# Differential attention with values and turns of older rounds placed behind the scores, exponentials and mix of the new one

## The chip, the cores and the metric

The kernel runs on 1 core of one Trainium2 chip. The metric is device time in microseconds (us) of one execution. A run is one execution; the profile is of another execution of the same program, with its own time.

## The reference, cut to what matters

The program is two decoder blocks in float32, one after the other, each of two layers, on 512 tokens ("latents") of width 1024; the second block also carries 256 context tokens. Each layer of the second block has, beside a gated recurrence and a Fourier mix, differential attention: four heads, two score maps for each head, 32 features in a map, 64 value features.

```python
def diff_softmax_attend(q, keys, vals, lam):
    s = jnp.einsum('bqhmd,bkhmd->bhmqk', q, keys).astype(jnp.float32) * (DA_QK ** -0.5)
    p = jax.nn.softmax(s, axis=-1)
    w = p[:, :, 0] - lam * p[:, :, 1]
    return jnp.einsum('bhqk,bkhv->bqhv', w.astype(vals.dtype), vals)
```

Latents attend to 768 keys (latents and context), context tokens to the 256 of the context. In the last layer only latents have queries. The result goes through a norm with a gain.

## The kernel before, in words

The program is a list of steps, `plan`, made once by generators. Each engine walks the whole list and issues its own part of every step, in the list's order, and waits on semaphores for what others have made. So the order of the list is the order of the instructions on each of the five engines; nothing is reordered later. TensorE is PE, VectorE DVE, ScalarE ACT, GpSimd POOL, and SP issues the transfers of weights.

Weight products are made of three float32r matmuls (`products`, L703): weights and activations are split into a high and a low part. A `Prepare` step loads one slab of weights, ACT writes its high part (`w_hi`), POOL the low part (`w_lo`). `project` (L574) yields the matmuls of a slab in two halves of 24 matmuls (12 with one span of tokens); what empties the banks of one job stands in the piece of the next.

Differential attention is in `diff_attention` (L2237). A round is one "pair": 128 queries of one head (a chunk `c` of two heads, a tile `i`, a half `par`), both maps. There are 24 rounds in the first layer of the second block (2 chunks, 4 latent and 2 context tiles, 2 heads) and 16 in the last. A round's work, in its own order:

1. `DiffScores`: PE makes the scores of both maps (L2403, 4 matmuls, 8 in the trace, since float32 takes two passes); DVE takes the negative maximum of each map (L2424).
2. `DiffExp`: ACT makes both exponentials with their sums (L2440), each freeing the two banks of its map; DVE makes the reciprocals and the factor of the second map (L2455, L2457); ACT scales the first map in place (L2444).
3. `DiffMix`: DVE adds the second map times its factor (L2466). This makes the weights `w`.
4. `DiffTurn`: PE transposes the six 128x128 blocks in two groups of three (L2475), each group into one bank, and ACT and DVE copy one group each to `b_pt` (L186, L762).
5. `DiffValues`, once for two rounds (two heads): 24 matmuls with the values (L2489), then one copy to `b_y`, on ACT or DVE by turns (`copy_out`, L739). After the last tile of a chunk comes `SubNorm` (L2521): ACT squares, PE sums, ACT takes the root, DVE scales.

In the trace all ACT instructions carry L186, so they are told apart by the tile they write: `b_p` exponentials and scaling, `b_pt` turn copies, `b_y` value copies.

`attention()` (L2330) is a pipeline written out by hand. Step s of it yields, in this order: values of round s-3, turn of s-2, exponentials of s-1, scores of s, mix of s-1. `weave` (L270) puts pieces of the projections of the recurrence (`rec.project(0)`, 14 pieces) between the steps: 14/24 of a piece for each step in the first layer, 14/16 in the last, so a step has one half job of projections behind it or none. Below these are called filled and unfilled steps. By that count the first layer has ten unfilled steps among its 24 rounds, the last has two among 16 (the first and the ninth).

There are eight PSUM banks, handed out by a free list (`Banks`, L199): `take` gives a bank whose neighbour is in use, else the one that has been free longest; `take_neighbours` gives the first whole pair, for the scores of one map. A bank may be handed out before it has been read; PE then waits for the semaphore of its last reader (`wait_drained`, L233). The exponentials give their banks back to the list in the step after the scores were made. The probabilities `b_p` have two buffers, the turned blocks four, the statistics four.

Of the kernel before, what the change touches and what calls it, by code (L numbers as in the profile page):

```python
# [12 lines left out]
ALU = mybir.AluOpType  # L13
# [9 lines left out]
T2 = S + CTX  # L23
# [2199 lines left out]
Rope = namedtuple("Rope", "m n dst chunk use copied")  # L2223
DiffScores = namedtuple("DiffScores", "m pair c i par uses")
DiffExp = namedtuple("DiffExp", "m pair i uses")
DiffMix = namedtuple("DiffMix", "m pair i")
DiffTurn = namedtuple("DiffTurn", "m pair group use")
DiffValues = namedtuple("DiffValues", "m pair c i use")
SubNorm = namedtuple("SubNorm", "m n chunk span copied use")
# [7 lines left out]
def diff_attention(k, l, hx, y, sides, begins, start):  # L2237
# [49 lines left out]
    def scores(n):  # L2287
        c, i, par = pairs[n]
        score_uses[n] = [k.banks.take_neighbours() if i < ST else [k.banks.take()] for _ in range(2)]
        return [DiffScores(m, n, c, i, par, score_uses[n])]  # L2290

    def exps(n):
        for uses in score_uses[n]:
            for use in uses:
                k.banks.give(use)
        return [DiffExp(m, n, pairs[n][1], score_uses[n])]
# [32 lines left out]

    def attention():  # L2330
        last, k.banks.in_pairs = len(pairs), True
        for step in range(last + 3):
            piece = []
            if 0 <= step - 3 < last:
                piece += values(step - 3)
            if 0 <= step - 2 < last:
                piece += turn(step - 2)
            if 0 <= step - 1 < last:
                piece += exps(step - 1)
            if step < last:  # L2340
                piece += scores(step)
            if 0 <= step - 1 < last:
                piece.append(DiffMix(m, step - 1, pairs[step - 1][1]))
            yield piece
        k.banks.in_pairs = False

# [81 lines left out]
def scalar_diff_exp(k, act, st):  # L2428
    m, p, stats = st.m, st.m.probs[st.pair % 2], st.m.stats[st.pair % 4]
    a, b = key_span(st.i)[0][0], T2  # L2430
    if st.pair >= 2:
        turned = m.turn_uses[st.pair - 2][-1]
        act.wait_ge(k.full[turned.bank].sem, turned.full)
    else:
        for sem, value in reached(k, m.start):
            act.wait_ge(sem, value)
    for mp in range(2):
        first = st.uses[mp][0]
        act.wait_ge(k.on["diff_max"].sem, k.on["diff_max"].at((m.l, st.pair, mp)))
        act.activation(p[:, mp, a:b], score_columns(k, st, mp), ACT.Exp, bias=stats[:, mp:mp + 1],  # L2440
                       accum_out=stats[:, 2 + mp:3 + mp]).then_inc(
            k.drained[first.bank].sem, k.drained[first.bank].mark(act, first.empty))
    act.wait_ge(k.on["diff_over"].sem, k.on["diff_over"].at((m.l, st.pair)))
    act.activation(p[:, 0, a:b], p[:, 0, a:b], ACT.Identity, scale=stats[:, 4:5]).then_inc(  # L2444
        k.on["diff_probs"].sem, k.on["diff_probs"].mark(act, (m.l, st.pair)))


def vector_diff_exp(k, dve, st):
    m, l, stats, on = st.m, st.m.l, st.m.stats[st.pair % 4], k.on["diff_over"]
    for mp in range(2):  # L2450
        first = st.uses[mp][0]
        dve.wait_ge(k.drained[first.bank].sem, first.empty)
    for sem, value in reached(k, k.lam_ready):
        dve.wait_ge(sem, value)
    k.nc.vector.reciprocal(stats[:, 4:6], stats[:, 2:4]).then_inc(on.sem, on.mark(dve, (l, st.pair)))  # L2455
    dve.wait_ge(on.sem, on.at((l, st.pair)))
    k.nc.vector.tensor_tensor(stats[:, 6:7], stats[:, 5:6], k.neg_lam[:, l:l + 1], ALU.mult).then_inc(  # L2457
        k.on["diff_minus"].sem, k.on["diff_minus"].mark(dve, (l, st.pair)))


def vector_diff_mix(k, dve, st):
    m, p, stats, on = st.m, st.m.probs[st.pair % 2], st.m.stats[st.pair % 4], k.on["diff_mixed"]
    a, b = key_span(st.i)[0][0], T2
    dve.wait_ge(k.on["diff_minus"].sem, k.on["diff_minus"].at((m.l, st.pair)))
    dve.wait_ge(k.on["diff_probs"].sem, k.on["diff_probs"].at((m.l, st.pair)))
    k.nc.vector.scalar_tensor_tensor(p[:, 0, a:b], p[:, 1, a:b], stats[:, 6:7], p[:, 0, a:b], ALU.mult,  # L2466
                                     ALU.add).then_inc(on.sem, on.mark(dve, (m.l, st.pair)))


def tensor_diff_turn(k, pe, st):  # L2470
# [888 lines left out]
def order_of_work(k):  # L3359
# [45 lines left out]
    MixSum: vector_mix_sum, Merge: vector_merge, AddTo: vector_add_to, UpA: vector_up_a, UpV: vector_up_v,  # L3405
    SetUp: vector_setup, ModRow: vector_mod_row, ModColumns: vector_mod_columns, AdaScaled: vector_ada_scaled,
    AdaRest: vector_ada_rest, NormedY: vector_normed_y, AddedX: vector_added_x, Rope: vector_rope,
    DiffScores: vector_diff_scores, DiffExp: vector_diff_exp, DiffMix: vector_diff_mix, SubNorm: vector_sub_norm, Gated: vector_gated,
    MakeMasks: vector_make_masks, Keys: vector_keys, LogSums: vector_log_sums, LevelDecays: vector_level_decays,
    SameMasked: vector_same_masked, LogKeys: vector_log_keys, LevelQueries: vector_level_queries, LevelMasked: vector_level_masked, EndDecays: vector_end_decays,  # L3410
    EndStates: vector_end_states, EndOut: vector_end_out, HeadOut: vector_head_out, SplitY: vector_split_y,
# [4 lines left out]
    Begin: scalar_begin, StickScores: scalar_stick_scores, StickSums: scalar_stick_sums, SplitOut: scalar_split_out,  # L3416
    DilScores: scalar_dil_scores, MixNear: scalar_mix_near, MixGap: scalar_mix_gap, MixSum: scalar_mix_sum,
    Gate: scalar_gate, Merge: scalar_merge, UpA: scalar_up_a, UpV: scalar_up_v, SetUp: scalar_setup,
    AdaScaled: scalar_ada_scaled, DiffExp: scalar_diff_exp, SubNorm: scalar_sub_norm, Gated: scalar_gated,
    LogSums: scalar_log_sums, LogKeys: scalar_log_keys, LevelDecays: scalar_level_decays, EndGaps: scalar_end_gaps,  # L3420
    EndDecays: scalar_end_decays, HeadRoot: scalar_head_root, SplitY: scalar_split_y, FfGate: scalar_ff_gate,
    FfUp: scalar_ff_up,
# [81 lines left out]
```

## Time and profile before

| | us |
|---|---|
| median of 3 runs | 4383.35 |
| lowest and highest | 4379.22, 4386.64 |
| the profiled execution, its own time | 4371.79 |
| its span, first to last instruction | 4370.5 |

The span is the profile's; the difference to the execution's own time, 1.3 us, lies around it. PE is busy for 89% of the span. A row of the waits gives the waiting instruction, its line, whom it waited for, the total in us, how often, and the longest. A row of the timeline gives start and duration in us, engine, line, operation, output and inputs, and in brackets the idle time ahead of it and what ended that. Equal instructions in a row are merged and carry their count. The granted clock is the share of full speed that TensorE was allowed: 1.00 is 2.4 GHz, 0.50 is 1.2 GHz.

### The profile page before, as it was taken

Reading aid. Unit: us, or ns where it says so; the run is one execution under the profiler, and the core shown is the slowest. Engines: PE = TensorE matmul, PEld = TensorE weight load, DVE = VectorE, ACT = ScalarE, POOL = GpSimd, SP = SyncE. Lnnn points to the kernel's source line nnn. Section 1 sums busy time; section 2 is a strip of 40 time slices with the busy share of each in tenths; the row PEclk is TensorE's granted clock in tenths of the full one; section 3 lists DMA queues with packets and bytes.
Section 4 is the critical chain, followed back from the end, with each engine's and each line's share of the span. In section 5 each row is a group of like instructions: output and inputs, shape, how many; then the busy total and the mean of one; then the engine's idle time right before and its main releaser. Section 6 shows DMA issues by size and latency. Waiting matters only on the chain. (4 is left out here: it accounts for less than half of the span.)

```text
span 4370.5 us, 53200 instructions
## 1 busy us (share of the span) xinstructions
PE 3885.2 (89%) x21486; PEld 3238.2 (74%) x21486; DVE 1482.1 (34%) x2791; ACT 1432.6 (33%) x2434; POOL 1408.4 (32%) x1236
## 2 busy tenths in 40 slices
PE   6999899999889999887878778999987778878999
PEld 5776788888668888665767667888865567767887
DVE  3422422243325222433444534111142344444113
ACT  3434333233443233333332223211132433333222
POOL 2313444443144444110322222332322023233443
PEclk9999999999989999886788888999999778879999
DMA  3122222221322322100111330221211011111332
GB/s 105 59 87 97 87 96 88 89 95 58 106 73 92 107 97 97 53 22 6 49 53 54 101 112 29 68 64 52 66 41 65 15 34 30 34 39 48 104 100 68
DMA packets 309688, 299.42 MB, mean 69 GB/s; under 512 B 5771, under 2 KB 306885, under 8 KB 308933
## 3 DMA queue, kind: packets, MB, share of 16 engines
q1 hardware_dynamic: 307392, 295.06, 20.9%
q8 instruction: 173, 2.83, 0.3%
q10 hardware_dynamic: 2052, 0.95, 0.1%
q14 instruction: 71, 0.57, 0.0%
HBM read 293.90 MB, written 2.10 MB: 68 GB/s over the span
## 5 line engine op out<-in xcount | busy, mean ns | idle before, releaser
L544 POOL TENSOR_TENSOR w_lo<-w_raw,w_hi 128x512 fp32r<-128x512 f32 (+1 forms) x928 | 1091.5, 1207 | 2458.4 <-ACT w_hi L186 2458.4
L704 PE MATMUL banks<-b_h,w_hi 128*128 128x512 f32 (+1 forms) x1728 | 637.2, 369 | 31.3 <-DVE b_h L2069 18.6
L706 PE MATMUL banks<-b_h,w_lo 128*128 128x512 f32 (+1 forms) x1728 | 619.2, 358 | 0.0
L705 PE MATMUL banks<-b_h,w_hi 128*128 128x512 f32 (+1 forms) x1728 | 618.7, 358 | 0.0
L186 ACT ACTIVATE w_hi<-w_raw 128x1024 fp32r<-128x1024 f32 (+1 forms) x480 | 421.5, 926 | 373.7 <-PE banks L706 301.7
L704 PE MATMUL banks<-a_h,w_hi 128*128 128x512 f32 (+1 forms) x1344 | 518.7, 386 | 12.5 <-POOL w_lo L544 8.7
L706 PE MATMUL banks<-a_h,w_lo 128*128 128x512 f32 (+1 forms) x1344 | 510.6, 380 | 0.0
L705 PE MATMUL banks<-a_h,w_hi 128*128 128x512 f32 (+1 forms) x1344 | 507.2, 377 | 0.0
L704 PEld LDWEIGHTS banks<-b_h,w_hi 128*128 128x128 f32 x1728 | 341.6, 198 | 101.9 <-issue 30.5
L705 PEld LDWEIGHTS banks<-b_h,w_hi 128*128 128x128 f32 x1728 | 342.5, 198 | 49.7 <-issue 2.3
L706 PEld LDWEIGHTS banks<-b_h,w_lo 128*128 128x128 f32 x1728 | 341.7, 198 | 48.6
L704 PEld LDWEIGHTS banks<-a_h,w_hi 128*128 128x128 f32 x1344 | 257.2, 191 | 78.2 <-issue 27.4
L705 PEld LDWEIGHTS banks<-a_h,w_hi 128*128 128x128 f32 x1344 | 258.3, 192 | 48.9
L706 PEld LDWEIGHTS banks<-a_h,w_lo 128*128 128x128 f32 x1344 | 257.2, 191 | 50.3
L186 ACT ACTIVATE b_u<-b_u 128x768 f32<-128x768 f32 (+1 forms) x140 | 102.5, 732 | 392.1 <-DVE b_u L2919 276.5
L2948 PE MATMUL banks<-b_u 128*128 128x128 f32 x1120 | 172.9, 310 | 39.7 <-issue 31.2
L2948 PEld LDWEIGHTS banks<-b_u 128*128 128x128 f32 x1120 | 158.2, 220 | 48.1 <-issue 45.8
L704 PE MATMUL banks<-b_hidden,w_hi 128*128 128x512 f32 (+1 forms) x480 | 167.6, 349 | 0.6 <-DVE b_hidden L3188 0.6
L706 PE MATMUL banks<-b_hidden,w_lo 128*128 128x512 f32 (+1 forms) x480 | 167.5, 349 | 0.0
L705 PE MATMUL banks<-b_hidden,w_hi 128*128 128x512 f32 (+1 forms) x480 | 166.5, 347 | 0.0
L704 PE MATMUL banks<-w_hi,b_h 128*128 128x128 f32 (+1 forms) x480 | 150.4, 313 | 0.0
L705 PE MATMUL banks<-w_lo,b_h 128*128 128x128 f32 (+1 forms) x480 | 148.0, 308 | 0.0
(330 smaller groups left out, 6996.6 us busy)
## 6 DMA issues: line engine op xcount, KB each, us to landing
w_raw<-w_in SPq DMA_DIRECT2D x48, 1024.0 KB, 5.1
w_raw<-w_mod SPq DMA_DIRECT2D x48, 1024.0 KB, 5.2
w_raw<-w_up SPq DMA_DIRECT2D x44, 1024.0 KB, 5.1
w_raw<-w_ffn_in SPq DMA_DIRECT2D x40, 1024.0 KB, 5.1
w_raw<-w_in SPq DMA_DIRECT2D x40, 512.0 KB, 3.8
w_raw<-w_down SPq DMA_DIRECT2D x16, 1024.0 KB, 5.0
w_raw<-w_ffn_out SPq DMA_DIRECT2D x16, 768.0 KB, 4.3
w_raw<-w_ffn_out SPq DMA_DIRECT2D x16, 640.0 KB, 4.0
```

Of the source, the lines that this page charges most:

```text
L186: return self.engine.activation(out, in_, func, **kw)
L544: pool.engine.tensor_tensor(slab.home[1][:, flat], k.raw[slab.n % 2][:, flat], slab.home[0][:, flat].bitcast(F32), ALU.subtract).then_inc( ...
L704: nc.tensor.matmul(out, w_hi, x_hi, start=first, stop=False)
L705: nc.tensor.matmul(out, w_hi, x_lo, start=False, stop=False)
L706: return nc.tensor.matmul(out, w_lo, x_hi, start=False, stop=last)
L2948: done = k.nc.tensor.matmul(k.bank[use.bank][:, (i - i0) * P:(i - i0 + 1) * P], st.x[:, i * P:(i + 1) * P], st.x[:, i * P:(i + 1) * P], st ...
```

## The change

A step now yields: scores of round s, exponentials of s, values of s-2, turn of s-1, mix of s. The scaling of the first map (ACT) and the reciprocals (DVE) move out of `DiffExp` into `DiffMix`, so on ACT the copies of the values and the turn stand between a round's exponentials and its scaling. There is one step fewer (last + 2 instead of last + 3). The banks of the scores go back to the free list as soon as they are handed out in the list, ahead of the values and the turn of the same step. No instruction is added or removed.

```diff
@@ -2223,7 +2223,7 @@
 Rope = namedtuple("Rope", "m n dst chunk use copied")
 DiffScores = namedtuple("DiffScores", "m pair c i par uses")
 DiffExp = namedtuple("DiffExp", "m pair i uses")
-DiffMix = namedtuple("DiffMix", "m pair i")
+DiffMix = namedtuple("DiffMix", "m pair i uses")
 DiffTurn = namedtuple("DiffTurn", "m pair group use")
 DiffValues = namedtuple("DiffValues", "m pair c i use")
 SubNorm = namedtuple("SubNorm", "m n chunk span copied use")
@@ -2329,18 +2329,16 @@
 
     def attention():
         last, k.banks.in_pairs = len(pairs), True
-        for step in range(last + 3):
+        for step in range(last + 2):
             piece = []
-            if 0 <= step - 3 < last:
-                piece += values(step - 3)
+            if step < last:
+                piece += scores(step) + exps(step)
             if 0 <= step - 2 < last:
-                piece += turn(step - 2)
+                piece += values(step - 2)
             if 0 <= step - 1 < last:
-                piece += exps(step - 1)
+                piece += turn(step - 1)
             if step < last:
-                piece += scores(step)
-            if 0 <= step - 1 < last:
-                piece.append(DiffMix(m, step - 1, pairs[step - 1][1]))
+                piece.append(DiffMix(m, step, pairs[step][1], score_uses[step]))
             yield piece
         k.banks.in_pairs = False
 
@@ -2440,13 +2438,19 @@
         act.activation(p[:, mp, a:b], score_columns(k, st, mp), ACT.Exp, bias=stats[:, mp:mp + 1],
                        accum_out=stats[:, 2 + mp:3 + mp]).then_inc(
             k.drained[first.bank].sem, k.drained[first.bank].mark(act, first.empty))
+
+
+def scalar_diff_mix(k, act, st):
+    m, p, stats = st.m, st.m.probs[st.pair % 2], st.m.stats[st.pair % 4]
+    a, b = key_span(st.i)[0][0], T2
     act.wait_ge(k.on["diff_over"].sem, k.on["diff_over"].at((m.l, st.pair)))
     act.activation(p[:, 0, a:b], p[:, 0, a:b], ACT.Identity, scale=stats[:, 4:5]).then_inc(
         k.on["diff_probs"].sem, k.on["diff_probs"].mark(act, (m.l, st.pair)))
 
 
-def vector_diff_exp(k, dve, st):
-    m, l, stats, on = st.m, st.m.l, st.m.stats[st.pair % 4], k.on["diff_over"]
+def vector_diff_mix(k, dve, st):
+    m, l, p, stats, on = st.m, st.m.l, st.m.probs[st.pair % 2], st.m.stats[st.pair % 4], k.on["diff_over"]
+    a, b = key_span(st.i)[0][0], T2
     for mp in range(2):
         first = st.uses[mp][0]
         dve.wait_ge(k.drained[first.bank].sem, first.empty)
@@ -2456,15 +2460,10 @@
     dve.wait_ge(on.sem, on.at((l, st.pair)))
     k.nc.vector.tensor_tensor(stats[:, 6:7], stats[:, 5:6], k.neg_lam[:, l:l + 1], ALU.mult).then_inc(
         k.on["diff_minus"].sem, k.on["diff_minus"].mark(dve, (l, st.pair)))
-
-
-def vector_diff_mix(k, dve, st):
-    m, p, stats, on = st.m, st.m.probs[st.pair % 2], st.m.stats[st.pair % 4], k.on["diff_mixed"]
-    a, b = key_span(st.i)[0][0], T2
     dve.wait_ge(k.on["diff_minus"].sem, k.on["diff_minus"].at((m.l, st.pair)))
     dve.wait_ge(k.on["diff_probs"].sem, k.on["diff_probs"].at((m.l, st.pair)))
     k.nc.vector.scalar_tensor_tensor(p[:, 0, a:b], p[:, 1, a:b], stats[:, 6:7], p[:, 0, a:b], ALU.mult,
-                                     ALU.add).then_inc(on.sem, on.mark(dve, (m.l, st.pair)))
+                                     ALU.add).then_inc(k.on["diff_mixed"].sem, k.on["diff_mixed"].mark(dve, (m.l, st.pair)))
 
 
 def tensor_diff_turn(k, pe, st):
@@ -3405,7 +3404,7 @@
     MixSum: vector_mix_sum, Merge: vector_merge, AddTo: vector_add_to, UpA: vector_up_a, UpV: vector_up_v,
     SetUp: vector_setup, ModRow: vector_mod_row, ModColumns: vector_mod_columns, AdaScaled: vector_ada_scaled,
     AdaRest: vector_ada_rest, NormedY: vector_normed_y, AddedX: vector_added_x, Rope: vector_rope,
-    DiffScores: vector_diff_scores, DiffExp: vector_diff_exp, DiffMix: vector_diff_mix, SubNorm: vector_sub_norm, Gated: vector_gated,
+    DiffScores: vector_diff_scores, DiffMix: vector_diff_mix, SubNorm: vector_sub_norm, Gated: vector_gated,
     MakeMasks: vector_make_masks, Keys: vector_keys, LogSums: vector_log_sums, LevelDecays: vector_level_decays,
     SameMasked: vector_same_masked, LogKeys: vector_log_keys, LevelQueries: vector_level_queries, LevelMasked: vector_level_masked, EndDecays: vector_end_decays,
     EndStates: vector_end_states, EndOut: vector_end_out, HeadOut: vector_head_out, SplitY: vector_split_y,
@@ -3416,7 +3415,7 @@
     Begin: scalar_begin, StickScores: scalar_stick_scores, StickSums: scalar_stick_sums, SplitOut: scalar_split_out,
     DilScores: scalar_dil_scores, MixNear: scalar_mix_near, MixGap: scalar_mix_gap, MixSum: scalar_mix_sum,
     Gate: scalar_gate, Merge: scalar_merge, UpA: scalar_up_a, UpV: scalar_up_v, SetUp: scalar_setup,
-    AdaScaled: scalar_ada_scaled, DiffExp: scalar_diff_exp, SubNorm: scalar_sub_norm, Gated: scalar_gated,
+    AdaScaled: scalar_ada_scaled, DiffExp: scalar_diff_exp, DiffMix: scalar_diff_mix, SubNorm: scalar_sub_norm, Gated: scalar_gated,
     LogSums: scalar_log_sums, LogKeys: scalar_log_keys, LevelDecays: scalar_level_decays, EndGaps: scalar_end_gaps,
     EndDecays: scalar_end_decays, HeadRoot: scalar_head_root, SplitY: scalar_split_y, FfGate: scalar_ff_gate,
     FfUp: scalar_ff_up,
```

## Rows read from the trace of the kernel before

**Rows 1.** The page: span, busy PE, granted clock in 40 equal slices.
```profile
span 4370.5 us, 53200 instructions
...
PE 3885.2 (89%) x21486; PEld 3238.2 (74%) x21486; DVE 1482.1 (34%) x2791; ACT 1432.6 (33%) x2434; POOL 1408.4 (32%) x1236
...
PEclk9999999999989999886788888999999778879999
```

**Rows 2.** Windows: length, busy us and count of PE, PEld, DVE, ACT, POOL; clock; DMA.
```profile
1896.00:1992.00 96.00, 72.25 (x416) 53.17 (x416) 41.18 (x80) 45.88 (x95) 11.39 (x16) 0.82 0.06 17
1992.00:2096.00 104.00, 79.22 (x360) 58.19 (x357) 35.61 (x69) 35.50 (x77) 2.38 (x4) 0.54 0.00 1
3378.00:3448.00 70.00, 51.51 (x318) 39.28 (x319) 30.98 (x51) 33.16 (x62) 9.90 (x14) 0.90 0.08 23
3448.00:3522.00 74.00, 59.99 (x283) 46.85 (x282) 23.33 (x41) 21.98 (x43) 1.93 (x3) 0.56 0.00 1
```

**Rows 3.** PE's waits, attention of the first layer (1896 to 2118).
```profile
PE banks L2403 <- ACT b_p L186: 18.9, 15, 1.6
PE banks L2475 <- DVE b_p L2466: 17.7, 7, 2.9
PE banks L2521 <- ACT b_dt L186: 8.1, 4, 3.7
PE banks L2475 <- ACT b_y L186: 2.8, 4, 1.4
PE banks L2403 <- ACT b_pt L186: 2.3, 2, 1.6
```

**Rows 4.** PE's waits, attention of the last layer (3378 to 3554).
```profile
PE banks L2403 <- ACT b_p L186: 18.7, 14, 1.6
PE banks L2475 <- DVE b_p L2466: 7.6, 2, 4.7
PE banks L704 <- issue: 5.3, 1, 5.3
PE banks L2475 <- ACT b_y L186: 3.5, 4, 2.1
PE banks L2521 <- ACT b_dt L186: 2.4, 2, 1.2
PE banks L704 <- ACT b_p L186: 2.1, 1, 2.1
```

**Rows 5.** Timeline, opening of the attention in the last layer.
```profile
3378.60 1.59 PE L2403 MATMUL banks<-b_dk,b_dq 32*128 32x512 f32 x16 [0.61 <-DVE b_dv L762]
...
3380.23 1.82 DVE L2424 TENSOR_REDUCE b_ds<-banks 128x1 f32<-128x768 f32 x2 [1.77 <-PE banks L2403]
3381.23 0.90 ACT L186 ACTIVATE b_p<-banks,b_ds 128x768 f32<-128x768 f32 x1 [5.62 <-DVE b_ds L2424]
...
3383.40 0.94 ACT L186 ACTIVATE b_p<-b_p,b_ds 128x768 f32<-128x768 f32 x1 [0.30 <-DVE b_ds L2455]
```

**Rows 6.** Timeline, end of the attention in the last layer.
```profile
3542.82 1.02 DVE L2466 SCALAR_TENSOR_TENSOR b_p<-b_p,b_ds 128x768 f32<-128x768 f32 x1 [0.88 <-ACT b_p L186]
...
3543.89 1.54 PE L2475 MATMUL banks<-ident_c,b_p 128*128 128x128 f32 x6 [4.70 <-DVE b_p L2466]
```

**Rows 7.** Timeline, values and turn in the last layer, full clock.
```profile
3444.16 1.53 PE L2489 MATMUL banks<-b_pt,b_dv 128*64 128x128 f32 x24
...
3447.42 0.26 ACT L186 ACTIVATE b_y<-banks 128x128 f32<-128x128 f32 x1
...
3447.82 0.84 PE L2475 MATMUL banks<-ident_c,b_p 128*128 128x128 f32 x6 [2.13 <-ACT b_y L186]
```

**Rows 8.** Timeline, scores of one round at full clock.
```profile
3431.97 1.56 PE L2403 MATMUL banks<-b_dk,b_dq 32*128 32x512 f32 x8 [1.09 <-ACT b_p L186]
```

**Rows 9.** Timeline, an unfilled step and the next at half clock.
```profile
3450.22 2.93 PE L2403 MATMUL banks<-b_dk,b_dq 32*128 32x512 f32 x8 [1.55 <-ACT b_p L186]
3456.05 1.54 PE L2475 MATMUL banks<-ident_c,b_p 128*128 128x128 f32 x6 [2.90 <-DVE b_p L2466]
```

## The prediction

> **What bounds the kernel now.** The page first: PE is busy for 89% of a span of 4370.5 us [rows 1], so PE's own queue is read, and its granted clock. The line of the clock shows two places below 8 tenths, in the middle and at four fifths of the span; the attention stages lie there. The windows give them by stretch [rows 2]: the clock is 0.82 and 0.90 in the first part of each stage and 0.54 and 0.56 in the second, while PE is busy for 72.25, 79.22, 51.51 and 59.99 us. Neither DVE nor ACT is busy for half of any of the four, so what costs time is the order of small steps, not an engine's load.
>
> The waits of PE then say which order. In the first layer [rows 3] scores wait 18.9 us in 15 places for ACT's `b_p`, that is, for exponentials that must free a bank, and turns wait 17.7 us in 7 places for DVE's mix. In the last layer [rows 4] these are 18.7 us in 14 and 7.6 us in 2. The listed waits add to 49.8 and 39.6, together 89.4 us; what is not listed is below 2.5 us a line. All are on the path, since PE has nothing else in its queue and the next stage needs every round.
>
> The mechanism can be read from the code. Step s turns round s-2, then ACT copies the turn, and only behind that copy stand the exponentials of s-1, whose banks the scores of s want. So every step has turn, copy, one exponential, scores in a row: 18.9/15 = 1.26 and 18.7/14 = 1.34 us of waiting. In an unfilled step the maximum of s and the mix of s-1 come behind it, and the next turn waits another 2.9 us [rows 3, 9].
>
> **The change, part by part.** No instruction is added or removed; SP's transfers and POOL's splits keep their places among the pieces of projections. What counts is what each engine's queue has ahead of what.
>
> The chain of one round, uncovered, is in the opening: scores at 3378.60, maximum at 3380.23 (+1.63), exponential at 3381.23, scaling at 3383.40 [rows 5], that is 4.80 us; the scaling takes 0.94, and from the mix to the turn it is 3543.89 - 3542.82 = 1.07 [rows 6]. Together 6.8 us at full clock. At half clock the scores take 2.93 instead of 1.56 [rows 8, 9], so it is 8.2.
>
> *Scores.* Followed, the free list gives the scores of s+1 mostly the very banks of the scores of s. They wait for the second exponential of s, which ends 3381.23 + 1.8 - 3378.60 = 4.4 us after the scores of s began. In a filled step PE has scores 1.56, turn 0.84, half of the values' 1.53 [rows 7] and a half job of projections between them (an estimate: 24 matmuls at the mean of the stretch at 0.90, 51.51/318 = 0.16, are 3.9): 7.1 us, so nothing is left of the 1.26 and 1.34.
>
> *Turns in filled steps.* The turn of s stands a step later, behind those 7.1 us and the next scores: 8.7, over 6.8. No wait.
>
> *Unfilled steps.* Scores 0 to 1.6, turn of s-1 to 2.4, then scores of s+1 wait for the banks until 4.7 and end at 6.3, values end at 7.8, and the turn of s comes at 7.8, no wait for its mix. But its second group takes the bank that the values have just used (free list again), and that bank's copy stands on ACT behind the exponentials of s+1; their maximum stands on DVE behind the mix of s, which ends at 6.8. So maximum 6.9, exponentials 7.9 to 9.7, copy to 10.0, and PE waits from 8.2 to 10.1. Idle 2.3 + 1.9 = 4.2 us, against 2.9 + 2 x 1.3 = 5.5 now. At half clock scores and turn end at 4.4, the banks are free at 6.1, and the values end late enough to hide the rest: 1.7. In the first layer six full-size unfilled steps follow the opening, by the count of pieces three in the stretch at 0.82 and three in that at 0.54: 3 x 4.2 + 3 x 1.7 = 17.7. Three with context tiles have a third of the columns; I take 1.0 each, between 0 and 1.7. The last layer has one, between the clocks: 3.0. Sum 23.7.
>
> *Values behind a filled step.* The same bank, but the exponentials are earlier: they end at 4.4, the copy at 4.7, while PE wants the bank at 1.6 + 1.5 + 0.4 = 3.5: 1.2 us where ACT copies; where DVE does, behind the second maximum, 0.2. Half clock: about nothing. Some 12 such steps, mean 0.5: 5.7. The 2.8 and 3.5 us of `b_y` [rows 3, 4] are replaced by this.
>
> *Norm.* The 8.1 and 2.4 us [rows 3, 4] stay, and in five of six the square now also stands behind the exponentials: + 1.2 each, 16.5.
>
> *Opening.* The turn of round 0 comes straight after the scores of 0 and 1 (1.59 together [rows 5]) with nothing to cover the chain: 6.8 - 1.6 = 5.2 in each layer, 10.4, in place of the 2.1 that the first projection waits in the last layer [rows 4] and its like in the first.
>
> *Bank of a projection.* The 5.3 us that L704 waits once [rows 4] are, by the free list, a projection that got the bank of the one before it. With the scores' banks back in the list it gets an older one: 0.
>
> *End.* In the last layer the last exponentials were bare (4.7 us [rows 6]); now a half job lies beside them. Left: 1.0.
>
> **Sum.** After: 23.7 + 5.7 + 16.5 + 10.4 + 1.0 = 57.3 of waits, against 89.4: 32 us less. From the profiled execution's 4371.79 this gives 4340; that execution is 11.6 below the median of 4383.35, so for the median 4351. Bounds: nothing of the new waits, 89 less; all unfilled steps at 4.2 and all 12 value copies at the 2.13 of the row where a value copy came late behind other work of ACT [rows 7], about 4 less.
>
> The clock is in none of this. I take it as it is, stretch by stretch, since the new order removes gaps in one place and makes longer ones at the opening and in unfilled steps. Its price is in the rivals.
>
> **Rivals.** *The clock rises.* With the gaps in the second stretches gone, PE could keep the level of the first. 79.22 us at 0.54 would be 52 at 0.82, 59.99 at 0.56 would be 37 at 0.90: 50 us more, less some 11 of chain that full clock uncovers (three steps by 2.5, six copies by 0.5). Gain 71, 4312. For it: the fall to 0.54 comes where unfilled steps leave gaps of 2.9. Against it: PE is busy for 59.99 of 74 us there, at 0.56.
>
> *The clock falls, slower.* Now projections and values are neighbours on PE; afterwards scores, values, turn stand between half jobs, and the opening idles 5.2 us. If the first stretches went to the level of the second, 72.25 x 0.82 / 0.54 = 110 and 51.51 x 0.90 / 0.56 = 83: 69 us lost, against 32 and some 11 of chain covered: + 26, 4409. It decides once more than 41 us of clock are lost, six tenths of that. For it: 0.54 holds for a hundred microseconds with PE busy for 79.22 of 104, so busy time alone does not bring it back. Against it: at 0.90 the first stretch of the last layer stood 1.3 us gaps at every step.
>
> The Trainium skill (TensorE: Matmul & The Clock Gate, Part 4: PE-mode transpose) says that the full clock does not engage for transposes. By it turns between the half jobs would not help to hold the clock, which is what this rival needs. The trace agrees only in part: six transposes took 0.84 in one place [rows 7] and 1.54 in another [rows 6], so they do run at both levels. I leave this rival at one in ten.
>
> *The wait moves.* ACT becomes the bound: gates and splits of the projections stand ahead of the exponentials, which stand ahead of the copies. Then the lower bound of 4 us holds: 4379, no change. For it: [rows 7], a value copy late by 2.13. Against it: ACT is busy for under half of each stretch [rows 2].
>
> *It does not do what it says.* The scores still wait, since they get banks just used; only a filled step hides it. If half jobs were too short for the 4.4 us, the 1.3 would return at each. Time 4383. Against it: 7.1 over 4.4.
>
> **How the numbers follow.** 0.2% is 8.8 us, about what a measurement of this kernel can tell from no change. Forecast 0.60, clock rises 0.17, wait moves 0.11, clock falls 0.10, not as said 0.02. Faster: 0.60 + 0.17 + 0.02 of the moved waits that still gain over 8.8 = 0.79. No change: the rest of the moved waits and the last case, 0.11. Slower 0.10. The forecast's own range is 4330 to 4370 (unfilled steps at 1.7 or at 4.2, copies at 0 or 1.2, some clock either way). To hold eight in ten it reaches down past most of the clock rival, to 4298, and up to 4379.
>
> **What would show it.** Right: among PE's waits those of L2403 for `b_p` fall from 37.6 us to under 15, in the unfilled steps alone; L2475 waits for `b_y` grow above 6.3; L2475 waits for the mix remain at the openings, some 5 each; the 5.3 of L704 is gone; the attention stages end some 16 us nearer to their start. Wrong: a clock in the four stretches that differs by over 0.1, waits of L2475 for the mix in filled steps, or ACT without pause ahead of each exponential.

## The result and the profile after

| us | before | after |
|---|---|---|
| median of 4 runs each | 4381.28 | 4306.25 |
| lowest and highest | 4377.75, 4386.64 | 4293.77, 4308.38 |
| the profiled execution | 4371.79 | 4293.77 |

The ratio is 0.9823, with a 95% interval from 0.9809 to 0.9836: 75 us less. The direction was forecast and the time lies in the range; the gain is more than twice the 32 us of the forecast, and is that of the rival "the clock rises" (gain 71, given 0.17).

The page of the kernel after, to be held against [rows 1]:

```profile
span 4292.1 us, 53215 instructions
...
PE 3835.7 (89%) x21486; PEld 3200.4 (75%) x21486; DVE 1480.2 (34%) x2791; ACT 1431.4 (33%) x2434; POOL 1407.3 (33%) x1236
...
PEclk8999999999999999997798979999997888879999
```

The number of matmuls is the same, yet PE is busy for 3835.7 us and not for 3885.2. Equal work in less busy time points to a higher clock, so this one line already says that not only waits went.

Next the windows, cut at the first scores of each attention stage and at the first work of POOL behind it (length; busy us and count of PE, PEld, DVE, ACT, POOL; granted clock; DMA). The kernel before:

```profile
1896.30:2117.70 221.40, 164.85 (x840) 121.08 (x840) 81.98 (x163) 87.73 (x187) 14.94 (x21) 0.68 0.03 8
2117.70:3378.60 1260.90, 1105.54 (x6536) 944.66 (x6537) 433.39 (x808) 332.52 (x521) 359.91 (x328) 0.92 0.20 65
3378.60:3553.70 175.10, 130.93 (x708) 99.68 (x708) 66.30 (x113) 70.22 (x133) 15.38 (x21) 0.74 0.03 10
```

The kernel after:

```profile
1900.20:2088.70 188.50, 143.07 (x840) 107.82 (x840) 81.55 (x163) 87.35 (x187) 14.30 (x20) 0.76 0.03 9
2088.70:3344.50 1255.80, 1099.05 (x6540) 938.36 (x6540) 433.52 (x808) 332.38 (x521) 360.11 (x328) 0.92 0.21 66
3344.50:3479.10 134.60, 108.37 (x708) 83.13 (x708) 65.26 (x113) 69.29 (x133) 14.57 (x21) 0.87 0.04 13
```

The two stages are shorter by 32.9 and 40.5 us, together 73.4 of the 78.4 by which the spans differ. Idle time of PE (length less busy) goes from 56.6 + 44.2 = 100.7 to 45.4 + 26.2 = 71.7: 29 us. Busy time, with 840 and 708 matmuls in both, goes from 295.8 to 251.4: 44 us. So the waits gave what was forecast, and the clock, 0.68 and 0.74 before, 0.76 and 0.87 after, gave the larger part. The clock's own records agree: PE is busy at the level of 0.50 for 183.6 us before and for 97.9 after, and half of the difference is 43.

PE's waits in the first layer after (waiting line, for whom, total us, times, longest), to be held against [rows 3]:

```profile
PE banks L2401 <- ACT b_p L186: 11.8, 5, 3.0
PE banks L2474 <- DVE b_p L2465: 8.1, 3, 5.3
PE banks L2520 <- ACT b_dt L186: 5.6, 4, 2.3
PE banks L2474 <- ACT b_p L186: 3.7, 2, 2.3
PE banks L2474 <- ACT b_y L186: 3.6, 2, 2.3
...
PE banks L2474 <- DVE b_y L762: 1.0, 2, 0.5
```

And in the last layer, against [rows 4]:

```profile
PE banks L2474 <- ACT b_y L186: 5.3, 4, 2.1
PE banks L2474 <- DVE b_p L2465: 5.3, 1, 5.3
PE banks L2401 <- ACT b_p L186: 3.8, 2, 3.4
PE banks L2520 <- ACT b_dt L186: 2.5, 2, 1.3
PE banks L2474 <- DVE b_y L762: 2.3, 2, 1.3
```

Scores (L2401 now) wait for exponentials in 7 places instead of 29, for 15.6 us instead of 37.6. The timeline of the last layer after shows a step without work of the projections and how its wait is made:

```profile
3402.92 1.56 PE L2401 MATMUL banks<-b_dk,b_dq 32*128 32x512 f32 x8
...
3404.41 0.87 PE L2474 MATMUL banks<-ident_c,b_p 128*128 128x128 f32 x6
...
3408.68 2.17 PE L2401 MATMUL banks<-b_dk,b_dq 32*128 32x512 f32 x8 [3.40 <-ACT b_p L186]
```

Scores and turn follow one another without a pause, as in the filled steps without values; then the next scores wait 3.40 us, and with 2.17 in place of 1.56 they already run partly at the low clock.

### The profile page after: what moved, and what is told of

Read it like the earlier page. It is cut to its first block and busy times, and to the rows that moved or that the text cites. A ratio compares the mean times of both kernels' runs of the same rounds, so it can differ in the third digit from the quotient of the medians.

```text
span 4292.1 us, 53215 instructions
## 1 busy us (share of the span) xinstructions
PE 3835.7 (89%) x21486; PEld 3200.4 (75%) x21486; DVE 1480.2 (34%) x2791; ACT 1431.4 (33%) x2434; POOL 1407.3 (33%) x1236
## 3 DMA queue, kind: packets, MB, share of 16 engines
q8 instruction: 173, 2.83, 0.3%
## 5 line engine op out<-in xcount | busy, mean ns | idle before, releaser
L704 PEld LDWEIGHTS banks<-b_h,w_hi 128*128 128x128 f32 x1728 | 337.3, 195 | 87.3 <-ACT b_h L186 21.1
L705 PEld LDWEIGHTS banks<-b_h,w_hi 128*128 128x128 f32 x1728 | 337.9, 196 | 49.1 <-issue 2.5
```

What stands on the lines that cost most here:

```text
L704: nc.tensor.matmul(out, w_hi, x_hi, start=first, stop=False)
L705: nc.tensor.matmul(out, w_hi, x_lo, start=False, stop=False)
```

## Experiments

All are compared with both kernels. "Idle" and "busy" are PE's in the two stages of the profiled execution, by windows like those above; "low" is the time of the stages at the level of 0.50, twice their length times what the clock lacks to 1.00, from the clock's own records. The profiled execution's time stands beside the median, since the clock differs between executions of one kernel. Outside the two stages, where all kernels have the same work, the fifteen profiled executions take 3964.9 to 3984.0 us: a difference of up to 19 us between two of them need not come from the stages.

| kernel | median (lowest to highest) | profiled | idle | busy | low |
|---|---|---|---|---|---|
| before | 4381.3 (4377.8 to 4386.6) | 4371.8 | 100.7 | 295.8 | 232 |
| before, again | 4380.5 (4375.4 to 4385.5) | 4385.5 | 102.0 | 298.3 | 242 |
| after | 4306.3 (4293.8 to 4308.4) | 4293.8 | 71.7 | 251.4 | 124 |
| after, again | 4298.0 (4292.9 to 4303.9) | 4303.9 | 70.4 | 266.9 | 158 |
| gap | 4338.2 (4329.4 to 4352.3) | 4352.3 | 87.1 | 279.6 | 175 |
| gap_small | 4320.7 (4318.7 to 4322.9) | 4318.7 | 75.9 | 274.4 | 159 |
| pause | 4325.5 (4316.3 to 4327.8) | 4324.1 | 86.4 | 267.8 | 176 |
| exps_ahead | 4327.6 (4323.2 to 4337.5) | 4337.5 | 71.1 | 283.6 | 183 |
| scale_back | 4335.7 (4327.5 to 4340.5) | 4327.5 | 78.9 | 278.4 | 189 |
| banks_late | 4314.0 (4310.3 to 4322.1) | 4316.4 | 72.4 | 262.0 | 146 |
| ydve | 4291.1 (4285.3 to 4295.2) | 4295.2 | 68.1 | 251.8 | 125 |
| fine | 4280.8 (4251.9 to 4292.4) | 4251.9 | 55.7 | 226.4 | 42 |
| best1 | 4257.0 (4255.4 to 4265.0) | 4265.0 | 46.8 | 249.8 | 101 |
| best2 | 4247.4 (4235.6 to 4255.4) | 4242.2 | 49.9 | 219.1 | 26 |
| best3 | 4248.2 (4243.0 to 4270.4) | 4243.0 | 39.0 | 227.0 | 44 |

**How much of the 44 us is one execution's luck.** Both kernels once more, unchanged.

> The kernel after once more, unchanged, for a second profiled execution. Theory: the waits of the two stages are fixed by the order of the queues, so their idle time of 71.7 us comes back within 2 us, and the stages' busy time (251.4 us) within 15, since one execution's falls of the clock may last longer than another's. Rival (the higher clock of the first profile was one lucky execution): busy time of 280 us or more, as in the kernel before (295.8).

> The kernel before once more, for a second profiled execution: idle time 100.7 us within 2, busy time of the stages 295.8 within 15. Rival (the kernel before was unlucky): busy time under 275 us.

Idle time came back within 1.3 us in both. Busy time came back within 2.5 us before, and 15.5 us higher after, just outside the 15 that were allowed. With both executions of each, the waits give 101.4 - 71.1 = 30 us and the clock 297.1 - 259.2 = 38. The clock is no luck, but its size is uncertain by some ten microseconds. Where the two executions of the kernel after part can be seen in windows of 10 us, from the same step of the last layer on. The first:

```profile
3404.50:3414.50 10.00, 5.43 (x38) 3.79 (x38) 6.33 (x10) 7.16 (x14) 2.77 (x4) 0.83 0.00 0
3414.50:3424.50 10.00, 9.04 (x36) 7.51 (x38) 2.56 (x5) 2.95 (x6) 0.00 (x0) 0.59 0.01 2
3424.50:3434.50 10.00, 10.00 (x42) 7.79 (x40) 3.83 (x7) 3.11 (x6) 0.00 (x0) 0.50 0.00 0
3434.50:3444.50 10.00, 9.45 (x68) 7.55 (x67) 3.85 (x8) 3.36 (x7) 0.00 (x0) 0.71 0.01 2
3444.50:3454.50 10.00, 8.96 (x87) 7.87 (x86) 6.46 (x13) 6.63 (x14) 0.00 (x0) 1.00 0.00 0
```

The second:

```profile
3403.30:3413.30 10.00, 5.54 (x40) 4.00 (x38) 6.24 (x10) 7.17 (x14) 2.77 (x4) 0.83 0.00 0
3413.30:3423.30 10.00, 8.93 (x36) 7.50 (x38) 2.56 (x5) 3.06 (x6) 0.00 (x0) 0.60 0.01 2
3423.30:3433.30 10.00, 10.00 (x42) 7.69 (x42) 3.83 (x7) 3.11 (x6) 0.00 (x0) 0.50 0.00 0
3433.30:3443.30 10.00, 9.45 (x58) 8.43 (x54) 3.83 (x7) 3.35 (x7) 0.00 (x0) 0.50 0.01 2
3443.30:3453.30 10.00, 10.00 (x42) 8.13 (x41) 3.63 (x6) 3.27 (x7) 0.00 (x0) 0.50 0.00 0
```

Both do the same work. Both fall behind the gap of 3.4 us, come back briefly, and fall again, at 3416 and 3415, behind two gaps of 1.26 and 0.87 us at the norm; then one is on its way back in the fourth window and at 1.00 in the fifth, the other stays at 0.50 with PE busy for 10.00 of 10.00. So the falls come at the same places of the queues; when the clock returns was not explained by anything I looked at.

**Do the small gaps bring the clock down?** In `attention()` of the kernel after, a step ends with a wait of PE alone:

```diff
+                piece.append(Gap(score_uses[step][1][0]))
...
+def tensor_gap(k, pe, st):
+    pe.wait_ge(k.drained[st.use.bank].sem, st.use.empty)
```

`gap_small` takes `score_uses[step][0][0]`, the first exponential; `pause` puts one block of six copies on ACT behind the sixth round, for which PE waits, and nothing else.

> The kernel after, and at the end of each step PE waits for the second exponential of that step before it goes on to the half job. In a filled step PE is through with scores, turn and the values of every second step 2.4 to 3.9 us after the step began and the exponential ends at 4.4, so 0.5 to 2.0 us are left idle, some 1.25 in the mean as in the kernel before, in 28 filled steps: about 30 to 35 us of waits. Theory (the clock follows the small gaps of every step): the granted clock of the two attention stages falls from 0.76 and 0.87 back towards 0.68 and 0.74, which costs another 20 to 44 us; time 4355 to 4380. Rival (the clock goes with the order of scores, values and turns among the projections, not with the gaps): the clock stays at 0.76 and 0.87 and only the waits are lost, 4336 to 4341.

> As the run that waits for the second exponential in every step, but PE waits for the first, which ends about 1.0 us earlier. There 14 half jobs waited 23.8 us, 2.2 to 3.1 each at full clock; here about as many wait 1.1 to 1.3 each, 10 to 15 us. In the traces so far a gap of 0.8 to 1.4 us at full clock had a fall of the clock within 7 us in about half of the cases, one over 1.4 in nine of ten. Theory (the length of the single gap counts): half as many falls, 8 to 15 us of lower clock, time 4316 to 4330. Rival (any gap in every step holds the clock down, whatever its length): as much lower clock as with the long gaps, 25 to 30 us, time 4332 to 4345. Rival (gaps this short do nothing): the waits alone, 4311 to 4316.

> The kernel after with one block of idle time in each of the two stages: behind the sixth round's turn ACT makes six more copies of a map that nobody reads again, and PE waits for the last of them before the half job. PE should be idle for some 8 us in one place of each stage, 14 to 18 us in all, as much as the run with the waits in every step added (15.5 us by its trace, and 28 us of lower clock). Theory (each gap of over a microsecond brings one fall of the clock that lasts some steps, whatever its length, so the number of gaps counts): two more gaps, so at most two more falls, 3 to 12 us of lower clock: 4322 to 4334. Rival (the sum of idle time in a stage decides the clock): as much lower clock as in that run, 4340 to 4352.

PE's waits of `gap`, in the first layer and in the last:

```profile
PE banks L704 <- ACT b_p L186: 8.4, 7, 2.3
...
PE banks L704 <- ACT b_p L186: 15.4, 7, 3.1
```

And of `pause`, in either layer:

```profile
PE banks L704 <- ACT b_p L186: 8.1, 1, 8.1
```

`gap` puts 23.8 us into 14 places, `pause` 16.2 into two; as idle time of the stages both add about the same, 15.5 and 14.7 us, since what waits in one place is spared in another. `gap` costs 32 us of the median, `pause` 19 (8 more each against the second runs of the kernel after). Less the idle time, the block costs 5 to 13 us, and the same idle time cut into pieces 16 to 25. Between the two kernels it is 13 us of the median, and no run of `gap` is as fast as the slowest of `pause`, so the same idle time costs more in pieces. That this is the clock is shown only in part. Of the 12 us of busy time between them 6 are clock: PE is busy at the level of 0.50 for 145.4 us in `gap` and 132.7 in `pause`. The other 6 are matmuls that take longer at an equal level: with the busy time at 0.50 counted half, the stages hold 206.9 us of work in `gap`, 201.4 in `pause`, 202.5 and 201.7 in the kernel after. The time at the low level is the same in both, 175 and 176. The profiled execution of `gap` is also 16 us longer than that of `pause` outside the stages. Neither text forecast `gap` fully: 4338 is the rival's number, yet not for its reason, since it has only 15.5 us of waits. `gap_small`, with 12.8 us in 13 places (3.9 and 8.9 in the same two rows), costs 14 us of the median and lies where the theory put it; but its time at the low level, 159, is that of the second execution of the kernel after, so a price in clock is not shown for it.

To see what goes ahead of a fall I counted, over the fifteen profiled executions of the table, every idle stretch of PE over 0.2 us in the two stages that began at the full clock, and whether the clock fell between its start and 7 us after its end. The 7 us are a distance for counting, nothing else. The 26 falls in the last 6 us of a stage are left out; most stand in a wait for POOL that reaches past the stage. The stretches stand close together, so one fall can count behind several. The two columns on the right therefore keep only stretches that stand alone, with no other of 0.8 us or more from 7 us ahead of them to the fall, or to 7 us behind them.

| idle stretch | so many | fall behind it | standing alone | fall behind it |
|---|---|---|---|---|
| 0.2 to 0.8 us | 134 | 38 | 37 | 5 |
| 0.8 to 1.4 | 134 | 64 | 32 | 8 |
| 1.4 to 2.0 | 59 | 49 | 25 | 22 |
| over 2.0 | 129 | 114 | 93 | 89 |

Of the 184 falls 177 had an idle stretch of 1.2 us or more in the 7 us ahead; of all moments at full clock 43% have one. Alone, the stretches over 1.4 us are followed by a fall nearly always, the shorter ones seldom. The kernel before has 31 and 30 stretches of 1.4 us or more in its two executions, at the scores (up to 1.6 us, 1.26 and 1.34 in the mean) and at the turns (2.9) [rows 3, 4]; the kernel after has 15 in each, at the openings, in unfilled steps and at the norm.

**Which part of the change carries it.** `exps_ahead` is the kernel before with the exponentials put straight behind their scores, which also gives the banks back earlier, and the mix put first in its step; `scale_back` and `banks_late` are the kernel after with one part undone.

```diff
@@ exps_ahead: attention() of the kernel before
+            if 0 <= step - 1 < last:
+                piece.append(DiffMix(m, step - 1, pairs[step - 1][1]))
             if 0 <= step - 3 < last:
                 piece += values(step - 3)
             if 0 <= step - 2 < last:
                 piece += turn(step - 2)
-            if 0 <= step - 1 < last:
-                piece += exps(step - 1)
             if step < last:
-                piece += scores(step)
-            if 0 <= step - 1 < last:
-                piece.append(DiffMix(m, step - 1, pairs[step - 1][1]))
+                piece += scores(step) + exps(step)
@@ banks_late: the kernel after, the banks of the scores
     def exps(n):
-        for uses in score_uses[n]:
-            for use in uses:
-                k.banks.give(use)
...
                 piece += turn(step - 1)
             if step < last:
+                for use in score_uses[step][0] + score_uses[step][1]:
+                    k.banks.give(use)
```

In `scale_back` the scaling and the reciprocals stand in `DiffExp` again, as in the diff of the change read backwards.

> The kernel before with one thing changed: the exponentials of round s stand straight behind its scores, ahead of the half job, and the mix of s-1 stands first in its step. Values, turn, scores follow one another on PE as in the kernel before, with turns two rounds and values three rounds behind. The 37.6 us of scores that wait for exponentials and the turns that wait for the mix (25.3 us) should go but for the unfilled steps, where scores still wait 1 to 2 us: waits of 35 to 55 us in place of 97.6. Theory (the gaps set the clock): the clock of the stages rises to 0.76 and 0.87 or more, though the order on PE is that of before, and the time is 4280 to 4315. Rival (the order of the kinds of matmuls sets the clock): the clock stays at 0.68 and 0.74 and only the waits go, 4325 to 4345.

> The kernel after, but the reciprocals and the scaling of the first map stand in the exponentials' step again, ahead of the copies of the values and the turn. Theory: on ACT the copies come 0.9 us later and on DVE behind the end of the exponentials; that lengthens the waits for the banks of turns and values in unfilled steps and at full clock (12.2 us now for the tile of the values), by 5 to 15 us in all, with little change of the clock: 4310 to 4325. Rival (the moved scaling is what lets the turn come without wait and holds the clock): 4350 or more.

> The kernel after, but the banks of the scores go back to the free list behind the values and the turn of the step, as they were out during these before. Theory (the early give-back carries only the waits for banks of projections and of second turn groups): the free list is short by four banks, so turn groups, values and projections get banks that were used just before; 5 to 20 us more waits for copies, among them the 5.3 us of a projection in the last layer, and a clock lower by up to 0.05: 4312 to 4340. Rival (the bank give-back is what frees the steps and so the clock): time back to 4360 to 4380.

`banks_late` lies in the theory's range, 8 to 16 us above the kernel after, but not by its mechanism: the idle time of 72.4 us is no longer than in the kernel after, the 5.3 us of a projection did not come back, and its busy time of 262.0 lies between the two executions of that kernel. So what the early give-back carries is not shown. The other two did not do as their theories had it. `exps_ahead` has all of the lower idle time (71.1) and still a busy time of 283.6; its 4327.6 is the rival's number. Its timeline shows a gap that the theory had not looked at:

```profile
3387.36 1.72 ACT L186 ACTIVATE b_r_f<-b_r_f 128x768 f32<-128x768 f32 x2 [0.70 <-DVE b_r_f L2780]
3388.99 1.13 ACT L186 ACTIVATE w_hi<-w_raw 128x512 fp32r<-128x512 f32 x2
...
3390.03 0.26 ACT L186 ACTIVATE b_y<-banks 128x128 f32<-128x128 f32 x1
...
3390.43 1.19 PE L2473 MATMUL banks<-ident_c,b_p 128*128 128x128 f32 x6 [4.32 <-ACT b_y L186]
```

The copy of the values now stands behind the gates of the last projection and the split of weights on ACT, and the turn that got the values' bank waits 4.32 us for it. Its waits in the last layer:

```profile
PE banks L2473 <- ACT b_y L186: 9.9, 4, 4.5
```

`scale_back` lengthens the same wait in the order of the kernel after, as it puts the scaling ahead of that copy; the last layer again, against 5.3 us in 4 places above:

```profile
PE banks L2473 <- ACT b_y L186: 10.3, 4, 3.4
```

It adds 7 us of idle time and 27 (to the first execution of the kernel after) or 12 (to the second) of busy time. Since it has PE's order of the kernel after, the order of the kinds of matmuls is not needed to lose the clock. That it does nothing at all is not shown: `exps_ahead` has the idle time of the kernel after and 13 falls against 12, yet 183 us at the low level against 124 and 158, and its own long gaps were not taken out.

**What is left in the kernel after.** `ydve` copies the values always on DVE; `fine` splits half jobs of two spans once more and gives nearly every step, and the opening, a piece; `best1` is both, with the norm's sum a step later. `best2` has the values first in the step, the norm's square and sum ahead of the exponentials and its root behind the mix; in `best3` the values come one round later still.

```diff
@@ ydve
-                 copy_out(k, use, y[:, 4 + c, i * P:(i + 1) * P], k.bank[use.bank][:, 0:P], after=start)]
+                 Copy("dve", use, y[:, 4 + c, i * P:(i + 1) * P], k.bank[use.bank][:, 0:P], None, start)]
@@ fine
+def parted(filler):
...
+        job, a, b, parts = piece[at[0]]
+        yield piece[:at[0]] + [Half(job, a, (a + b) // 2, parts)]
+        yield [Half(job, (a + b) // 2, b, parts)] + piece[at[0] + 1:]
...
-    yield from weave(attention, rec.project(0), 14 / (24 if sides == 2 else 16))
+    yield from weave(attention, parted(rec.project(0)), 0.9 if sides == 2 else 1.0, 1.0)
@@ best2, with the last argument of weave replaced by a count for each step
+            if 0 <= step - 2 < last:
+                piece += values(step - 2)
             if step < last:
-                piece += scores(step) + exps(step)
-            if 0 <= step - 2 < last:
-                piece += values(step - 2)
+                piece += scores(step) + sums() + exps(step)
```

> The kernel after, with the copies of the values always on DVE, where they stand behind the maxima and not behind the exponentials. The 12.2 us that turns wait for the tile of the values (1.3 each in filled steps) should fall under 4: 8 us. Theory (gaps of 1.3 us bring falls of the clock in about half of the cases): 5 to 12 us more from the clock, 4284 to 4296. Rival (such short gaps do nothing to the clock): the waits alone, 4296 to 4300; if DVE's other work delays the copies as long, no change.

> The kernel after, with the half jobs of two spans split once more and the pieces spread so that nearly every step has one, and one ahead of the second scores in the opening. In the kernel after, the gaps over 2 us are the eleven of the openings (5.3 each) and of the unfilled steps (1.9 to 3.4). By the chain of 4.4 and 6.8 us and pieces of 2.25 us, the openings keep about 1.3, filled steps with no values 0.5, so 20 to 28 us of waits go. Theory (these gaps also bring the falls of the clock): half of the 119 us at half clock goes with them, another 15 to 30 us: 4250 to 4272. Rival (the clock has its level from the kinds of work in a step and not from the gaps, or smaller pieces of projections between the small matmuls bring it down): only the waits go or less, 4278 to 4300.

> Both of these, and the sums of the norm moved a step later, ahead of the next scores, where the squares are long done (1.2 to 1.3 us each in five places). Theory: waits of 62.7 us fall to about 25 and the stages run at full clock most of the time: 4225 to 4255. Rival (waits go but the clock stays where it is): 4265 to 4275.

> The kernel after with the two-span half jobs split once more, two pieces in the opening and one in every step but three with context tiles; the values first in the step and their copy always on DVE, so that their bank is read while the scores run; the squares and sums of the norm ahead of the exponentials, their root and scaling behind the mix. The gaps left of the last such version are 15 us for values' banks and 14 us at the norm in its 50.9 us of idle time; about 20 of these 29 us should go. Theory: idle time 30 to 38 us, half-clock time under 40 us, 4215 to 4250. Rival (the longer chain of a round, values ahead of scores and a norm among the exponentials, makes new waits of the same size; or the clock falls as often as before): 4255 to 4270.

> The last version with the values one round later still (three behind the scores), so that the copies of the turns they read are a whole step old: the 8.4 us that values wait for turned blocks there go, and two of the falls of the clock came behind such gaps of 2.1 and 2.5 us. Theory: 4228 to 4246. Rival (the additional step at the end, with nothing beside it, takes that back): 4246 to 4255.

`ydve` gains 7 to 15 us, as expected, though the wait for the values' tile only falls to 7.3 us and not under 4: DVE's copy stands behind the maxima. Its 125 us at the low level are no fewer than in the first execution of the kernel after, so a gain in clock is not shown. `fine` is not settled by its median of 4281, the rival's number; its runs lie 40 us apart, and the profiled one, the fastest, has 16 us less idle time and full clock in all but 42 us of the stages. `best1` lies between the two texts. `best2` has the lowest median, 0.9699 of the kernel before (0.9674 to 0.9724), some 133 us less than that and 51 to 59 less than the kernel after. It is there by the clock: its idle time is 49.9 us, not the 30 to 38 of the text, and its time at the low level 26. Its windows:

```profile
1903.60:2054.40 150.80, 121.28 (x840) 91.02 (x840) 82.45 (x169) 84.76 (x181) 14.57 (x20) 0.93 0.04 11
...
3310.50:3428.70 118.20, 97.85 (x708) 73.52 (x708) 65.84 (x117) 67.89 (x129) 14.60 (x20) 0.98 0.05 14
```

The 708 matmuls of the last layer take 97.85 us at 0.98, against 130.93 at 0.74 before. `best3` has the same median, the rival's number, but not for its reason: the additional step did not bring idle time back (39.0 us), and what took the gain is 44 us at the low level against 26.

## Where the prediction was right, and where it was wrong

**The step that failed** is "The clock is in none of this. I take it as it is, stretch by stretch, since the new order removes gaps in one place and makes longer ones at the opening and in unfilled steps." The clock gave 44 us of 73 in the first pair of executions, 38 of 68 with both pairs. The reason given sets gaps that go against gaps that come, without counting them. PE's idle stretches of 1.4 us or more in the two stages went from 31 and 30 to 15 in each execution after, and the falls of the clock from 16 and 19 to 12 in each. Fewer falls are somewhat over half of what the time at the low level lost (232 and 242 us to 124 and 158). The rest is that a fall lasted shorter, 15 us in the mean before, 10 and 13 after; why it did is open.

The rival "the clock rises" had the direction and, with 50 us less 11, the number; what spoke for it in the prediction, a fall where gaps of 2.9 lay, was the better evidence. That its number fits is in part luck. It let the second stretches of the stages come to the level of the first, 0.82 and 0.90; about the same stretches of the kernel after (1986 to 2070 and 3404 to 3459) stand at 0.68 and 0.75, in its second execution at 0.60 and 0.63, against 0.54 and 0.56 before [rows 2]. What I set against it, 59.99 us busy of 74 at 0.56 [rows 2], speaks of how the clock returns and not of why it falls: the second execution of the kernel after also stays at 0.50 with PE busy throughout.

The Trainium skill (TensorE: Matmul & The Clock Gate, "A second HAM failure mode: psum-queue depth-cycling") says that frequent short idle stretches between groups of matmuls are enough to make the clock go to and fro. The trace agrees, with 177 of 184 falls behind a stretch of 1.2 us or more.

**The waits.** Forecast 89.4 to 57.3, a gain of 32; idle time fell by 29.0 and 31.6 in the two pairs. By its terms:

- Scores: right but for a little. 15.6 us against "under 15", all in unfilled steps but for 0.4.
- Turns in filled steps: right, no wait for the mix. At context tiles I had 1.0 each; there turns waited four times, 6.5 us, twice for the mix and twice for ACT's `b_p` (8.1 and 3.7 in the waits above less the opening's 5.3).
- Unfilled steps: the scores waited 1.7 to 3.0 in the first layer and 3.4 in the last, forecast 2.3 at full clock. The 1.9 behind them for the values' bank came to 0.5 at most: the clock fell in most of these steps, and the values, 2.54 to 2.83 us instead of 1.53, hid it.
- Opening: 5.3 in each layer, forecast 5.2.
- Values' bank: 12.2 us for `b_y` in the four rows above, of which the forecast had 5.7 behind filled steps (twelve at 0.5 are 6.0) and a share of the 23.7 in unfilled ones. The mechanism is the one named, the copy behind ACT's exponentials.
- Norm: wrong by half. Forecast 16.5, measured 5.6 + 2.5 = 8.1. The square behind the exponentials costs more in one place only (0.87 to 2.27), and of the 3.7 at the end of the first layer's stage [rows 3] 0.88 is left.
- Bank of a projection: the 5.3 us are gone, but hardly for the reason given: in `banks_late` the scores' banks go back late and they stay gone. End: the 4.7 [rows 6] are gone too (forecast: 1.0 left).

**The other rivals.** The clock did not fall, with 0.76 and 0.87 against 0.68 and 0.74. Six turns took 0.87 us in the timeline above and 1.54 at the low level [rows 9]. The Trainium skill (TensorE: Matmul & The Clock Gate, Part 4: PE-mode transpose) says that the full clock does not engage for transposes; here they run at both levels, and the measurement decides. ACT did not become the bound, though the value copies behind it are among the three largest waits that are left. Stages end 33 and 41 us nearer to their start, not 16.

## What to carry to other kernels

Where the granted clock of a stage is below full speed, sort PE's idle stretches there by length before adding them up: here those over 1.4 us were nearly always followed by 3 to 48 us at half speed, and with half as many of them the clock gained at least as much as the waits. How long each fall lasts could not be forecast here, so profile more than one execution. Give every step of a hand-made pipeline a piece of independent matmuls; here smaller pieces, one in nearly every step, and copies that free a bank early took another 51 to 59 us.

## What was not expected of the hardware

- Idle stretches of 1.4 to 2.0 us at full clock that stood alone were followed by a fall in 22 of 25 cases, those from 0.8 to 1.4 in 8 of 32.
- Two executions did not leave the low level at the same time: with the same instructions and the same waits one came back 24 us after the fall at 3416, another 44 us after that at 3415, with PE busy for 9.45 to 10.00 of each 10 us on the way. What brings it back is open.
- One kernel's executions can differ by 40 us (`fine`, 4251.9 to 4292.4), while the idle time comes back within 1.3 us where two were profiled. How much of the 40 is the stages' clock is not shown, as one execution of `fine` was profiled.
